# A hybrid decoder layer on eight cores: input load and norms written into the first up pass, finer w_in dependencies, three buffers for the final norm

## The chip, the cores and the metric

The kernel runs on all 8 cores of one Trainium2 chip. Each core takes one prompt of the batch and 16 of the 128 sample rows, with all weights; the cores don't talk to each other. The metric is the time of one execution on the device, in microseconds, of the slowest core.

## The reference

One decoder layer and a final norm. Each core has 2080 rows of width 1024: 16 meta tokens, 16 sample rows, 2048 prompt rows.

```python
h = h + 0.5 * swiglu(rmsnorm(h, n1), w1g, w1u, w1d)        # FFN1, d_ff 2816
u = rmsnorm(h, nm) @ w_in                                  # 3592 columns
q, fz, iv, g, z, xbc, dt_raw = jnp.split(u, SPLITS, axis=-1)
...
xbc_act, conv_buf = causal_conv(xbc, s_conv, conv_w, conv_b)   # width 4, then SiLU
dt = jax.nn.softplus(dt_raw + dt_bias)
...
h = h + jnp.concatenate([o_hg, yz], axis=-1) @ w_out
h = h + 0.5 * swiglu(rmsnorm(h, n2), w2g, w2u, w2d)        # FFN2
...
y_prompt = rmsnorm(hp[:, N_META:], norm_final)
```

`o_hg` comes from a gated linear recurrence (four heads of 128, chunks of 64), `yz` from a state-space scan (eight heads of 64, chunks of 128) on the convolved columns with the step `dt`. The final states are outputs as well.

## The kernel before

The kernel is written in Bass with a small recorder of its own. `Prog.add` and `Prog.dma` append an operation to the list of its engine and note which earlier operations it depends on, by tracking objects `T` (one per buffer); `emit` writes each engine's list in exactly the order in which the Python code made it, with semaphore waits in front. There is no scheduler, but for `flush` in the mixer, which merges two streams by the share of each that is already placed. So the order of the Python code is the order on every engine, and DMA is issued in written order by SP alone. All compute operations carry the line of their helper: `act` L301, `tt` L304, `stt` L307, `ts` L310, `cp` L314 (ACT) and L316 (DVE, POOL), `mm` L319, `tr` L322, `ld` L325.

The hidden state `hT` stays in SBUF, transposed, in float32 (1024 features as 8 x 128 partitions, 2080 columns). The stages, in order:

1. Load (L349 to L359). 17 chunks of x, the first of 32 rows, the others of 128. Each goes by DMA into one of two stage buffers, eight PE transposes bring it into two PSUM banks, ACT copies one half to `hT` and DVE the other. `next_stage` alternates the two stage buffers for everything that is loaded, weights too.
2. `ffn` (L364). Its five column tiles `CT` have 416, 512, 512, 512 and 128 columns. First the norm of all tiles: Square on ACT, eight matmuls with ones on PE, Ln and Exp on ACT, eight scalings on DVE that write `xn`. Then the weights of two pairs of j-blocks are loaded (gate, up, down, 1 MB each, cast to bfloat16 by POOL). Then, for each of 11 j-pairs, all tiles: an up phase of 32 matmuls with Silu on ACT and a product on DVE, and the down phase of the pair before, whose results DVE adds to `hT`. The pass of j-pair 0 has up phases alone; the text calls it the first up pass, and up(i) its phase for tile i.
3. A barrier, then `w_in` (15 blocks of 256 columns) and `w_out` (4) through the two stage buffers, cast by ACT and DVE in turn.
4. `mixer_chunk`, 17 times: norm, projections with `win_b`, convolution on DVE, the two recurrences in merged streams, output projection. Buffers come from an arena (`Buf`); a new one waits for the last users of the memory that it takes. `raw` holds the columns for the convolution, written by two ACT copies. dt is projected behind them (L624 to L628), in a buffer `Bdt`; the second stream transposes it on PE, and DVE copies it (`dt_tok`). Chunk 0 also steps the states of the 16 sample rows.
5. FFN2, the same `ffn`, then per chunk the final norm, transposes back and the store of y.

Of the kernel before, what the change touches and what calls it, by code (L numbers as in the profile page):

```python
# [6 lines left out]
F32 = mybir.dt.float32  # L7
# [222 lines left out]
def _build_body(nc, P, stores, chk):  # L230
# [118 lines left out]
    xrows = [(0, 32)] + [(32 + 128 * i, 128) for i in range(16)]  # L349
    for ci, (r0, n) in enumerate(xrows):  # L350
        st, Tst = next_stage()
        ld(st[0:n, 0:1024], xin[r0:r0 + n, :], Tst, w=[Tst])
        for half in range(2):
            bk = (2 * ci + half) % 8
            for k in range(4):
                c = half * 4 + k
                tr(ps[bk][:, k * 128:k * 128 + n], st[0:n, c * 128:(c + 1) * 128], ident_f[0:n, 0:n], [Tst, Tconst], [Tps[bk]])
            eng = 'act' if half == 0 else 'dve'
            cp(eng, hT[:, half * 4:half * 4 + 4, r0:r0 + n], v3(ps[bk], 4)[:, :, 0:n], [Tps[bk]], [Th[ci]])  # L359

    chk('load')
    CT = [(0, 416), (416, 512), (928, 512), (1440, 512), (1952, 128)]

    def ffn(nk, wg, wu, wd):  # L364
        oo = PH
# [17 lines left out]
        Tsqb = T("sqb"); Trstd = T("rstd"); Ttln = T("tln"); Tsil = [T("sil0"), T("sil1")]  # L383
        for ti, (c0, n) in enumerate(CT):
            hh = hts(c0, n)
            act(sqb[:, :, 0:n], hT[:, :, c0:c0 + n], AF.Square, hh, [Tsqb])
            for c in range(8):
                mm(ps[4][:, 0:n], ones_b, sqb[:, c, 0:n], c == 0, c == 7, [Tsqb, Tconst], [Tps[4]])
            act(tln[:, 0:n], ps[4][:, 0:n], AF.Ln, [Tps[4]], [Ttln], scale=1.0 / D, bias=EPS)
            act(rstd[:, 0:n], tln[:, 0:n], AF.Exp, [Ttln], [Trstd], scale=-0.5)  # L390
            for c in range(8):
                stt('dve', xn[:, c, c0:c0 + n], hT[:, c, c0:c0 + n], nw(nk)[:, c:c + 1], rstd[:, 0:n],
                    ALU.mult, ALU.mult, hh + [Trstd, Tconst], [Txn[ti]])
# [56 lines left out]
        for jp in range(11):  # L450
            for ti in range(len(CT)):
                up_phase(jp, ti)
                if jp > 0:
                    down_phase(jp - 1, ti)
            if jp + 2 < 11:
                wq.append(load_jp(jp + 2))
        for ti in range(len(CT)):
            down_phase(10, ti)

    ffn(0, w1g, w1u, w1d)  # L460
    P.barrier()
# [7 lines left out]
    wout_b = sbat(oo, [128, 8, D], BF16); oo += 16384  # L469
    Twin = T("win"); Twout = T("wout")  # L470
    winv = w_in.rearrange("(c p) n -> p c n", p=128)
    woutv = w_out.rearrange("(c p) n -> p c n", p=128)
    for b in range(15):
        c0 = b * 256
# [3 lines left out]
        ld(sv, winv[:, :, c0:c0 + n], Tst, w=[Tst])  # L478
        cp('act' if b % 2 == 0 else 'dve', win_b[:, :, c0:c0 + n], sv, [Tst], [Twin])
    for b in range(4):  # L480
# [95 lines left out]
    def mixer_chunk(ci):  # L576
# [22 lines left out]
        def proj(col0, nfc, M=128):  # L599
            pb, Tpb = bank()  # L600
            for k in range(nfc):
                for c in range(8):
                    mm(pb[0:M, k * NT:(k + 1) * NT], win_b[:, c, col0 + k * 128:col0 + k * 128 + M], xn_m[:, c, :],
                       c == 0, c == 7, [Twin, Bxn.t], [Tpb])
            return pb, Tpb
# [16 lines left out]
        if first:  # L622
            chk('m0d')
        Bdt = Buf(1536, True)  # L624
        dtT = Bdt.f[0:8, 0:NT]
        pb, Tpb = proj(3584, 1, M=8)
        act(dtT, pb[0:8, 0:NT], AF.Exp, [Tpb, Tconst], [Bdt.t], bias=dtb)
        act(dtT, dtT, AF.Ln, [Bdt.t], [Bdt.t], bias=1.0)  # L628
        if first:
# [3 lines left out]
        for c in range(8):  # L633
            mm(pb[0:NT, :], xn_m[:, c, :], win_b[:, c, 1024:1536], c == 0, c == 7, [Twin, Bxn.t], [Tpb])
        v_tok = Bv.b[0:NT, 0:512]
        cp('act', v_tok, pb[0:NT, :], [Tpb], [Bv.t])
        if first:
            Bvf = Buf(2048, True)
            cp('dve', Bvf.f[0:32, :], pb[0:32, :], [Tpb], [Bvf.t])
        Bxn.free()  # L640

# [173 lines left out]
        n = TS_  # L815
# [158 lines left out]
    oo = PH  # L974
    fsq = sbat(oo, [128, 8, 128], BF16); oo += 2048
    frs = sbat(oo, [128, 128], F32); oo += 512
    fy = sbat(oo, [128, 8, 128], F32); oo += 4096
    Tfsq = T("fsq"); Tfrs = T("frs"); Tfy = T("fy")
# [84 lines left out]
```

How the kernel before makes its waits and increments, by code:

```python
                def run(engine):  # L178
                    seen = {}
                    for op in self.ops[ename]:
                        need = {}
                        for d in op.deps:
                            if d.dma:
                                key = tsem[id(d.dsem)]
                                val = d.dval
                            else:
                                key = engsem[d.eng]
                                val = d.ticket
                            kk = key.num
                            if kk not in need or need[kk][1] < val:
                                need[kk] = (key, val)
                        for kk, (key, val) in need.items():
                            if seen.get(kk, 0) < val:
                                engine.wait_ge(key, val)
                                seen[kk] = val
                        ins = op.fn(engine)
                        if op.dma:
                            ins.then_inc(tsem[id(op.dsem)], 16)
                        elif op.sig:
                            ins.then_inc(engsem[ename], 1)
```

## Time and profile before

| | us |
|---|---|
| median of 2 runs | 2988.07 (2986.88 to 2989.25) |
| the profiled execution | 2987.09 |
| its span, first to last instruction, on the slowest core (core 2) | 2985.5 |
| the spans of the eight cores | 2972.5 to 2985.5 |
| load of x, up to the first norm's Square | 60.8 |
| final norm, from about 2840 on | 145 |

In the profile's rows a start and a length stand in us, then engine, line, operation, output and inputs with shapes, and how many instructions are merged in the row; in brackets how long the engine had been idle and what released it. PE is the matmul engine, PEld its weight load, SPq the queue that issues DMA. In windows, each engine's busy time in the stretch stands with its count of instructions, then the TensorE clock that was granted (1.00 is 2.4 GHz, 0.50 is 1.2 GHz), the DMA engines' share and GB/s. All rows are of core 2.

### The profile page before, as it was taken

The numbers are of one execution on the slowest core, as the hardware profiler recorded it, in microseconds if no ns is written. First come the engines' busy times: TensorE is split into PE (matmuls) and PEld (weight loads), VectorE is DVE, ScalarE is ACT, GpSimd is POOL, SyncE is SP. The second block draws the span as 40 slices with busy tenths as digits, with TensorE's granted clock in tenths as the row PEclk, the third lists the DMA queues.
The fourth block names the chain that finished last, engine by engine and source line by source line (L and its number), as shares of the span: only waits on it lengthen the run. The fifth ranks groups of instructions, "written<-read, shape, count | busy, mean of one in ns | idle before, by whom it ended". The sixth has DMA issues, their size and how long they took to land.

```text
span 2985.5 us, 37613 instructions; the slowest of 8 cores (2972.5 to 2985.5 us)
## 1 busy us (share of the span) xinstructions
PE 1892.4 (63%) x12467; PEld 1126.3 (38%) x12467; DVE 1473.4 (49%) x2936; ACT 625.5 (21%) x1086; POOL 171.7 (6%) x127
## 2 busy tenths in 40 slices
PE   4799999980345455555544555555547999999833
PEld 3334444430223344444444444444423444444322
DVE  2555555561543444444444444444445555556643
ACT  2210101102100323333333332323323101010022
POOL 0101010000121000000000000000002010100000
PEclk7899999995555666666666666666658999999955
DMA  5312121008232000000000000000013121210011
GB/s 171 111 43 85 43 83 45 15 1 239 61 116 68 1 1 1 1 1 1 1 1 1 1 1 1 1 1 1 1 36 120 50 80 48 67 61 15 1 51 64
DMA packets 111667, 126.17 MB, mean 42 GB/s; under 512 B 4195, under 2 KB 101475, under 8 KB 111462
## 3 DMA queue, kind: packets, MB, share of 16 engines
q1 hardware_dynamic: 111478, 123.78, 13.1%
q8 instruction: 103, 1.69, 0.2%
q14 instruction: 86, 0.70, 0.1%
HBM read 106.25 MB, written 17.64 MB: 41 GB/s over the span
## 4 chain that ended last, share of the span: by engine, by line
PE 47%; DVE 28%; issue 11%; DMA 7%; ACT 5%; DVEq 1%; POOL 1%; ACTq 0%; SPq 0%; POOLq 0%
PE ps L319 45%; DVE t L307 19%; DVE t L304 6%; ACT t L301 4%; PE ps L322 2%; DVE t L310 2%; DMA t<-w_in 2%; DVEq L194 1%; DMA ssm_s<-t 1%; DMA t<-xin 1%; DMA t<-s_ssm 1%; ACT L301 1%; DMA hg_s<-t 1%; POOL t L304 1%; DMA t<-s_hg 1%
## 5 line engine op out<-in xcount | busy, mean ns | idle before, releaser
L319 PE MATMUL ps<-t,t 128*128 128x128 bf16 (+9 forms) x11750 | 1787.4, 309 | 880.7 <-DVE t L304 396.6
L319 PEld LDWEIGHTS ps<-t,t 128*128 128x128 bf16 (+5 forms) x11750 | 1040.3, 120 | 1597.0 <-issue 1182.9
L307 DVE SCALAR_TENSOR_TENSOR t<-ps,t 128x512 f32<-128x512 f32 (+2 forms) x880 | 519.3, 591 | 97.8 <-DVE t L307 24.7
L301 ACT ACTIVATE t<-ps 128x512 f32<-128x512 f32 (+5 forms) x453 | 218.0, 482 | 1180.1 <-PE ps L319 1169.5
L304 DVE TENSOR_TENSOR t<-t,ps 128x512 bf16<-128x512 f32 (+3 forms) x338 | 208.3, 616 | 505.8 <-PE ps L319 497.5
L307 DVE SCALAR_TENSOR_TENSOR t<-t,t,t 128x128 f32<-128x128 f32 (+5 forms) x784 | 307.8, 393 | 149.3 <-ACT t L301 69.7
L301 ACT ACTIVATE t<-t 128x512 f32<-128x512 f32 (+11 forms) x348 | 199.2, 593 | 375.7 <-DVE t L304 182.8
L304 DVE TENSOR_TENSOR t<-t,t 128x512 f32<-128x512 f32 (+5 forms) x377 | 207.0, 575 | 94.0 <-POOL t L304 53.9
L304 DVE TENSOR_TENSOR t<-ps,t 128x512 f32<-128x512 f32 (+5 forms) x184 | 100.9, 557 | 198.6 <-PE ps L319 151.5
L322 PE MATMUL ps<-t,t 128*128 128x128 f32 (+6 forms) x551 | 119.2, 358 | 117.9 <-DVE t L307 79.0
L316 POOL CAST t<-t 128x2048 bf16<-128x2048 f32 x66 | 125.9, 1922 | 952.3 <-PE ps L319 742.3
L310 DVE TENSOR_SCALAR t<-t,t 128x128 f32<-128x128 f32 (+2 forms) x145 | 49.2, 339 | 256.8 <-PE ps L319 168.2
L301 ACT ACT_TABLE_LOAD x73 | 93.7, 1283 | 267.9 <-PE ps L319 124.2
L322 PEld LDWEIGHTS ps<-t,t 128*128 128x128 f32 (+6 forms) x551 | 82.7, 180 | 153.0 <-issue 150.8
L314 ACT COPY t<-ps 128x512 f32<-128x512 f32 (+4 forms) x118 | 64.3, 545 | 326.3 <-PE ps L322 256.4
L319 PE MATMUL ps<-t 128*64 128x64 bf16 (+2 forms) x166 | 36.4, 260 | 90.6 <-DVE t L304 90.6
L314 ACT CAST t<-t 128x512 bf16<-128x512 f32 (+2 forms) x60 | 48.2, 803 | 205.6 <-DMA t<-w_in 86.0
L316 POOL COPY t<-t 128x24 f32<-128x24 f32 (+1 forms) x20 | 9.0, 452 | 1341.3 <-DVE t L307 1224.1
L316 DVE COPY t<-ps 128x8 f32<-128x8 f32 (+5 forms) x92 | 35.7, 388 | 93.0 <-PE ps L322 73.2
L319 PEld LDWEIGHTS ps<-t 128*64 128x64 bf16 (+2 forms) x166 | 19.3, 132 | 104.9 <-issue 103.9
L316 DVE CAST t<-t 128x2048 bf16<-128x2048 f32 (+1 forms) x11 | 11.5, 1045 | 81.9 <-DMA t<-w_in 55.5
L304 POOL TENSOR_TENSOR t<-t,t 128x512 f32<-128x512 f32 x32 | 33.8, 1059 | 123.2 <-DMA t<-s_hg 57.4
(16 smaller groups left out, 77.8 us busy)
## 6 DMA issues: line engine op xcount, KB each, us to landing
t<-w_in SPq DMA_DIRECT2D x14, 1024.0 KB, 7.4
t<-w1g SPq DMA_DIRECT2D x11, 1024.0 KB, 7.7
t<-w1u SPq DMA_DIRECT2D x11, 1024.0 KB, 5.6
t<-w1d SPq DMA_DIRECT2D x11, 1024.0 KB, 5.7
t<-w2g SPq DMA_DIRECT2D x11, 1024.0 KB, 7.2
t<-w2u SPq DMA_DIRECT2D x11, 1024.0 KB, 5.4
t<-w2d SPq DMA_DIRECT2D x11, 1024.0 KB, 4.9
t<-xin SPq DMA_DIRECT2D x16, 512.0 KB, 4.2
```

The lines of the kernel that those rows point to most:

```text
L194: engine.wait_ge(key, val)
L301: P.add('act', lambda e: e.activation(out=out, in_=in_, func=func, bias=bias, scale=scale), r, w)
L304: P.add(eng, lambda e: e.tensor_tensor(out=out, in0=a, in1=b, op=op), r, w)
L307: P.add(eng, lambda e: e.scalar_tensor_tensor(out=out, in0=a, scalar=sc, in1=b, op0=op0, op1=op1), r, w)
L310: P.add(eng, lambda e: e.tensor_scalar(out=out, in0=a, scalar1=s1, scalar2=s2, op0=op0, op1=op1), r, w)
L314: P.add('act', lambda e: e.copy(out=out, in_=in_), r, w)
L316: P.add(eng, lambda e: e.tensor_copy(out=out, in_=in_), r, w)
L319: P.add('pe', lambda e: e.matmul(out, lhsT, rhs, start=start, stop=stop), r, w)
L322: P.add('pe', lambda e: e.transpose(out, in_, idn), r, w)
```

## The change

- The load of x is no longer a stage. `load_chunk` holds its body, with PSUM banks 4 to 7 alone. `ffn` takes a `prep`, which for FFN1 loads the chunks of one tile. Before the weights are loaded, `ffn` prepares and normalises tile 0; in the pass of j-pair 0 it does so for tile i+1 right behind the up phase of tile i. FFN2 does the norms in the same way, without loads.
- `Twin` becomes one tracking object per block of `w_in`, each projection depends on its blocks, and the blocks are loaded in another order.
- In `mixer_chunk` the projection of dt, with its Exp and Ln, moves from in front of the v projection to behind the convolution and its three Silus. The norm output `Bxn` is freed there and no longer before the convolution's buffers are taken.
- The final norm has three sets of `fsq`, `frs`, `fy` in turn.

```diff
-    for ci, (r0, n) in enumerate(xrows):
+    def load_chunk(ci):
+        r0, n = xrows[ci]
         st, Tst = next_stage()
...
-            bk = (2 * ci + half) % 8
+            bk = 4 + (2 * ci + half) % 4
...
+    TILE_CHUNKS = [[0, 1, 2, 3], [4, 5, 6, 7], [8, 9, 10, 11], [12, 13, 14, 15], [16]]
+
+    def prep_x(ti):
+        for ci in TILE_CHUNKS[ti]:
+            load_chunk(ci)
+
+    def ffn(nk, wg, wu, wd, prep=None):
...
-        for ti, (c0, n) in enumerate(CT):
+        def norm_tile(ti):
+            c0, n = CT[ti]
             hh = hts(c0, n)
...
+        if prep is not None:
+            prep(0)
+        norm_tile(0)
         wq = [load_jp(0), load_jp(1)]
...
                 up_phase(jp, ti)
                 if jp > 0:
                     down_phase(jp - 1, ti)
+                elif ti + 1 < len(CT):
+                    if prep is not None:
+                        prep(ti + 1)
+                    norm_tile(ti + 1)
...
-    ffn(0, w1g, w1u, w1d)
+    ffn(0, w1g, w1u, w1d, prep=prep_x)
...
-    Twin = T("win"); Twout = T("wout")
+    Twin = [T("win%d" % b) for b in range(15)]; Twout = T("wout")
...
-    for b in range(15):
+    for b in [2, 3, 0, 1, 6, 7, 8, 9, 10, 11, 12, 13, 14, 4, 5]:
...
+            wts = [Twin[b] for b in range(col0 // 256, (col0 + (nfc - 1) * 128 + M - 1) // 256 + 1)]
...
-                       c == 0, c == 7, [Twin, Bxn.t], [Tpb])
+                       c == 0, c == 7, wts + [Bxn.t], [Tpb])
...
-        Bdt = Buf(1536, True)
-        dtT = Bdt.f[0:8, 0:NT]
-        pb, Tpb = proj(3584, 1, M=8)
-        act(dtT, pb[0:8, 0:NT], AF.Exp, [Tpb, Tconst], [Bdt.t], bias=dtb)
-        act(dtT, dtT, AF.Ln, [Bdt.t], [Bdt.t], bias=1.0)
...
-        Bxn.free()
...
         cp('pool', raw[:, :, 0:3], raw[:, :, TS_:TS_ + 3], [Traw], [Traw])
+        Bdt = Buf(1536, True)
+        dtT = Bdt.f[0:8, 0:NT]
+        pb, Tpb = proj(3584, 1, M=8)
+        act(dtT, pb[0:8, 0:NT], AF.Exp, [Tpb, Tconst], [Bdt.t], bias=dtb)
+        act(dtT, dtT, AF.Ln, [Bdt.t], [Bdt.t], bias=1.0)
+        Bxn.free()
...
+    for i in range(3):
+        a = sbat(oo, [128, 8, 128], BF16); oo += 2048
+        b_ = sbat(oo, [128, 128], F32); oo += 512
+        c_ = sbat(oo, [128, 8, 128], F32); oo += 4096
+        fbufs.append((a, b_, c_, T("fsq%d" % i), T("frs%d" % i), T("fy%d" % i)))
     for ci, (r0, n) in enumerate(xrows):
         hh = [Th[ci]]
+        fsq, frs, fy, Tfsq, Tfrs, Tfy = fbufs[ci % 3]
```

How instructions stand on the engines is shown at three places. On PE, at the end of the load and the start of FFN1, before; t_48 and t_49 are the two stage buffers, t_60 the squares, t_50 the normalised `xn`, t_53 and t_54 gate and up weights:

```order
L322 MATMUL ps<-t_44,t_49 128x128 x8
L322 MATMUL ps<-t_44,t_48 128x128 x8
L319 MATMUL ps<-t_60,t_46 128x416 x8
L319 MATMUL ps<-t_60,t_46 128x512 x24
L319 MATMUL ps<-t_60,t_46 128x128 x8
L319 MATMUL ps<-t_50,t_53 128x416 x8
L319 MATMUL ps<-t_50,t_54 128x416 x8
```

The same place with the change:

```order
L322 MATMUL ps<-t_44,t_49 128x128 x8
L319 MATMUL ps<-t_60,t_46 128x416 x8
L319 MATMUL ps<-t_50,t_53 128x416 x8
L319 MATMUL ps<-t_50,t_54 128x416 x8
L319 MATMUL ps<-t_50,t_53 128x416 x8
L319 MATMUL ps<-t_50,t_54 128x416 x8
L322 MATMUL ps<-t_44,t_48 128x128 x8
L322 MATMUL ps<-t_44,t_49 128x128 x8
L322 MATMUL ps<-t_44,t_48 128x128 x8
L322 MATMUL ps<-t_44,t_49 128x128 x8
L319 MATMUL ps<-t_60,t_46 128x512 x8
L319 MATMUL ps<-t_50,t_53 128x512 x8
```

The transposes of tile 1's four chunks and its eight norm matmuls now stand between up(0) and up(1). In the queue of SP, at the same place, before (t_44, t_45 are constants):

```order
L325 DMA t_48<-xin 32x1024
L325 DMA t_49<-xin 128x1024
L325 DMA t_48<-xin 128x1024
L325 DMA t_49<-xin 128x1024
L325 DMA t_48<-xin 128x1024
```

and with the change:

```order
L325 DMA t_48<-xin 32x1024
L325 DMA t_49<-xin 128x1024
L325 DMA t_48<-xin 128x1024
L325 DMA t_49<-xin 128x1024
L325 DMA t_48<-w1g 128x8x256
L325 DMA t_49<-w1u 128x8x256
L325 DMA t_48<-w1d 128x2x1024
L325 DMA t_49<-w1g 128x8x256
L325 DMA t_48<-w1u 128x8x256
L325 DMA t_49<-w1d 128x2x1024
L325 DMA t_48<-xin 128x1024
L325 DMA t_49<-xin 128x1024
```

Six weight blocks now stand between the fourth chunk of x and the fifth. On ACT, in a mixer chunk, from the raw copies on, before; t25 is `raw`, t691 dt, t694 v, t695 and t697 the convolution's two accumulators, t683 the forget gate:

```order
L314 COPY t25_67<-ps2 128x4x128
L314 COPY t25_67<-ps3 128x4x128
L301 ACTIVATE t691_733<-ps4,t3_45 8x128
L301 ACTIVATE t691_733<-t691_733 8x128
L314 CAST t694_736<-ps5 128x512
L301 ACTIVATE t699_741<-t695_737 128x512
L301 ACTIVATE t702_744<-t697_739 128x512
L301 ACTIVATE t702_744<-t695_737 128x512
L301 ACTIVATE t683_725<-t683_725 128x512
```

and with the change, where dt is t701, v t692 and the accumulators t693 and t695:

```order
L314 COPY t25_67<-ps2 128x4x128
L314 COPY t25_67<-ps3 128x4x128
L314 CAST t692_734<-ps4 128x512
L301 ACTIVATE t697_739<-t693_735 128x512
L301 ACTIVATE t700_742<-t695_737 128x512
L301 ACTIVATE t700_742<-t693_735 128x512
L301 ACTIVATE t701_743<-ps5,t3_45 8x128
L301 ACTIVATE t701_743<-t701_743 8x128
L301 ACTIVATE t683_725<-t683_725 128x512
```

Exp and Ln of dt have moved from in front of v's cast to behind the three Silus. DVE's order behind the convolution is the same in both: the first product of the forget gate, then the copy of the transposed dt, then the gate's next operations and the scan. In the final norm only the buffers differ, not the order.

## Rows read from the trace of the kernel before

**Rows 1.** Windows: norms ahead of FFN1, then its first up pass.

```profile
60.80:99.70 38.90, 13.55 (x34) 4.13 (x33) 26.16 (x27) 19.22 (x14) 12.59 (x6) 0.59 0.72 215
99.70:131.30 31.60, 31.58 (x169) 15.97 (x170) 13.47 (x24) 6.93 (x13) 0.30 (x1) 0.91 0.00 1
```

**Rows 2.** Timeline: two copies to hT in the load of x, DVE.

```profile
22.98 0.69 DVE L316 COPY t<-ps 128x512 f32<-128x512 f32 x1 [2.07 <-PE ps L322]
...
28.81 0.69 DVE L316 COPY t<-ps 128x512 f32<-128x512 f32 x1 [1.83 <-PE ps L322]
```

**Rows 3.** Timeline: first weight DMA, norms, the last Silu of the first up pass.

```profile
58.48 0.38 SPq L325 DMA_DIRECT2D t<-w1g  x1
...
60.82 2.98 ACT L301 ACTIVATE t<-t 128x3328 bf16<-128x3328 f32 x1
...
68.23 8.90 DVE L307 SCALAR_TENSOR_TENSOR t<-t,t,t 128x416 bf16<-128x416 f32 x8 [6.33 <-ACT t L301]
...
77.28 4.14 ACT L301 ACTIVATE t<-t 128x512 f32<-128x512 f32 x2 [1.49 <-DVE t L307]
...
86.24 2.37 POOL L316 CAST t<-t 128x2048 bf16<-128x2048 f32 x1 [1.63 <-DMA t<-w1d]
...
90.04 6.74 DVE L307 SCALAR_TENSOR_TENSOR t<-t,t,t 128x512 bf16<-128x512 f32 x8 [0.88 <-ACT t L301]
...
93.59 3.57 PE L319 MATMUL ps<-t,t 128*128 128x512 bf16 x8 [8.54 <-ACT t L301]
...
130.95 0.28 ACT L301 ACTIVATE t<-ps 128x128 f32<-128x128 f32 x1 [0.62 <-PE ps L319]
```

**Rows 4.** Chain that ended last, FFN1: start, length, what.

```profile
611.57 7.51 PE ps L319 x34
```

**Rows 5.** Windows of PE: busy, granted clock, DMA share, GB/s.

```profile
103.70:105.70 2.00, 2.00 (x8) 0.60 0.00 0
...
2272.00:2273.00 1.00, 1.00 (x6) 0.61 0.07 16
```

**Rows 6.** Timeline of ACT: last cast of w_out on it, chunk 0's norm.

```profile
748.07 1.90 ACT L314 CAST t<-t 128x2048 bf16<-128x2048 f32 x1 [6.47 <-DMA t<-w_out]
...
751.08 1.28 ACT L301 ACT_TABLE_LOAD   x1 [0.60 <-PE ps L319]
```

**Rows 7.** Timeline of ACT: first Square and last Silu, FFN2's norms and up pass.

```profile
2230.56 2.98 ACT L301 ACTIVATE t<-t 128x3328 bf16<-128x3328 f32 x1 [14.51 <-DMA conv_p<-t]
...
2301.16 0.28 ACT L301 ACTIVATE t<-ps 128x128 f32<-128x128 f32 x1 [0.62 <-DVE t L304]
```

**Rows 8.** Timeline: one mixer chunk, from the second raw copy to the scan.

```profile
1459.06 0.59 ACT L314 COPY t<-ps 128x512 f32<-128x512 f32 x1 [1.20 <-PE ps L319]
...
1460.96 0.36 ACT L301 ACTIVATE t<-ps,t 8x128 f32<-8x128 f32 x1
...
1461.59 0.35 DVE L310 TENSOR_SCALAR t<-t,t 128x128 f32<-128x128 f32 x1 [15.28 <-PE ps L319]
...
1461.86 0.20 PE L322 MATMUL ps<-t,t 8*128 8x8 f32 x1 [0.52 <-ACT t L301]
...
1475.95 1.35 ACT L301 ACTIVATE t<-t 128x512 bf16<-128x512 f32 x2 [5.18 <-DVE t L307]
...
1476.37 0.16 DVE L316 COPY t<-ps 128x8 f32<-128x8 f32 x1
...
1478.64 0.17 DVE L316 COPY t<-ps 128x8 f32<-128x8 f32 x1 [0.19 <-PE ps L319]
...
1479.96 1.22 DVE L700 TENSOR_TENSOR_SCAN t<-t,t 128x512 f32<-128x512 f32 x1 [1.15 <-ACT t L301]
```

**Rows 9.** Timeline of ACT in the final norm: copy, next Square, next copy.

```profile
2852.71 0.58 ACT L314 COPY t<-ps 128x512 f32<-128x512 f32 x1 [5.04 <-PE ps L322]
2853.19 1.06 ACT L301 ACTIVATE t<-t 128x1024 bf16<-128x1024 f32 x1
...
2861.20 0.59 ACT L314 COPY t<-ps 128x512 f32<-128x512 f32 x1 [4.97 <-PE ps L322]
```

More of the change, by code:

```diff
@@ L359, in _build_body @@
             cp(eng, hT[:, half * 4:half * 4 + 4, r0:r0 + n], v3(ps[bk], 4)[:, :, 0:n], [Tps[bk]], [Th[ci]])
-    chk('load')
     CT = [(0, 416), (416, 512), (928, 512), (1440, 512), (1952, 128)]
-    def ffn(nk, wg, wu, wd):
+    TILE_CHUNKS = [[0, 1, 2, 3], [4, 5, 6, 7], [8, 9, 10, 11], [12, 13, 14, 15], [16]]
[3 more added lines that the diff above has]
+    def ffn(nk, wg, wu, wd, prep=None):
         oo = PH
@@ L478, in _build_body @@
         ld(sv, winv[:, :, c0:c0 + n], Tst, w=[Tst])
-        cp('act' if b % 2 == 0 else 'dve', win_b[:, :, c0:c0 + n], sv, [Tst], [Twin])
+        cp('act' if b % 2 == 0 else 'dve', win_b[:, :, c0:c0 + n], sv, [Tst], [Twin[b]])
     for b in range(4):
@@ L633, in mixer_chunk @@
         for c in range(8):
-            mm(pb[0:NT, :], xn_m[:, c, :], win_b[:, c, 1024:1536], c == 0, c == 7, [Twin, Bxn.t], [Tpb])
+            mm(pb[0:NT, :], xn_m[:, c, :], win_b[:, c, 1024:1536], c == 0, c == 7, [Twin[4], Twin[5], Bxn.t], [Tpb])
         v_tok = Bv.b[0:NT, 0:512]
@@ L974, in _build_body @@
     oo = PH
[L975 to L978, printed above, removed]
+    fbufs = []
+    for i in range(3):
[3 more added lines that the diff above has]
+        fbufs.append((a, b_, c_, T("fsq%d" % i), T("frs%d" % i), T("fy%d" % i)))
     for ci, (r0, n) in enumerate(xrows):
         hh = [Th[ci]]
+        fsq, frs, fy, Tfsq, Tfrs, Tfy = fbufs[ci % 3]
         act(fsq[:, :, 0:n], hT[:, :, r0:r0 + n], AF.Square, hh, [Tfsq])
```

## The prediction

> **What bounds the kernel now.** I read the page's slices first, then windows at the edges that the change touches, then each edge's timeline. From 60.8 to 99.7 us PE is busy 13.6 of 38.9 us: these are the norms ahead of the first FFN, and nothing of the FFN runs yet. Behind them comes the first pass of up phases (five column tiles of j-pair 0), 31.6 us with PE full, DVE busy 13.5 and DMA at 0 [rows 1]. The second FFN repeats both. So the two norm passes, and the load ahead of the first, are time in which PE stands, and the question is whether the new order fills it.
>
> In the load stage the third 128-row chunk of x is copied out at 22.98 + 0.69 = 23.7, the one that uses the same stage buffer next at 28.81: a pair of chunks takes 5.8 to 6.0 [rows 2].
>
> **Part 1: load and norms move into the first up pass.** The view that decides is the order. PE takes its matmuls as written: up(0), then the transposes of four chunks, then the eight norm matmuls of tile 1, then up(1). Up(1) needs the xn that DVE makes from these norm matmuls. So PE has no up work while tile 1 is loaded and normalised, and the transposes of tile 1 can't start while up(0) runs. Only DMA into two stage buffers goes ahead, and these carry six weight blocks first. The overlap is a chain: up, load, norm, up. I add it up.
>
> Prefix: x0 to x3 are there at 23.7, where the first Square stood at 60.8. Norm of tile 0 took from 60.82 to 68.23 + 8.90, so 16.3, two POOL weight casts in it, as now [rows 3]. Up(0) starts at about 40.1.
>
> An up phase is 32 matmuls. At full rate 34 of 512 columns took 7.51, so 0.22 each; eight at half rate took 3.57, 0.45 each [rows 3, 4]. The granted clock averaged 0.60 from 103.7 to 105.7 and 0.61 from 2272 to 2273: the step from 0.50 (1.2 GHz) to 1.00 (2.4 GHz) came near 105.3 and 2272.8, about 5.6 and 2.8 us after PE began its burst behind a gap [rows 5]. Half of that is lost, 1.4 to 2.8, mean 2.1. Up of 512 columns: 32 x 0.22 + 2.1 = 9.1, I take 9.0; of 416 8.0; of 128 3.2, at half rate. Bounds of the first: 7.0 and 14. The Trainium skill, "TensorE: Matmul & The Clock Gate", section "HAM oscillation — how this bites in real kernels", says that bursts of matmuls between waits for DMA start slow every time. It speaks against this change, and the trace agrees; a sum without it would be 8 x 2.1 = 17 us lower.
>
> x4 to x7: the second stage buffer comes free when POOL has cast the last weight of j-pair 1, which ended at 86.24 + 2.37, 30.1 after the first weight DMA at 58.48 [rows 3]. That DMA now goes out at about 20.1, so x5 can be fetched from 50.2; with 3.7 for a load, 1.9 for its eight transposes and the 6.0 per pair the last copy ends near 62.3, 14.1 after up(0) ended at 48.2. For tiles 2 and 3 two chunks lie ready: 6.0 + 2.6 + 1.9 + the copy's tail is 11.1.
> Norm of a 512-column tile with nothing beside it: Square to first scaling was 7.41 at 416 columns; 512 lengthen Square by 0.5, the matmuls by 0.6, Ln and Exp by 0.2: 8.7. Scalings 6.74, hand-over 0.14: 15.5 [rows 3]. New in it: Silu and Ln alternate now, so Ln gets a table load of 1.28, and this stands behind the wait for PE, not under it (751.08, released by PE) [rows 6]. 16.8. Before, a good part lay beside the neighbour tile's scalings. Tile 4 (128 columns): load 2.8, norm 8.0 (a 128-wide one takes 8.0 from Square to the copy out [rows 9], less 1.3 for transposes, plus 1.3), up 3.2.
> Sum: 23.7 + 16.3 + 8.1 + 14.1 + 16.8 + 9.0 + 2 x (11.1 + 16.8 + 9.0) + 14.0 = 175.8. Before, the last Silu of the pass ended at 131.2 [rows 3]. **+44.6.**
>
> **FFN2** has the same order without loads. Before: Square at 2230.56, last Silu of the pass ends 2301.4: 70.9 [rows 7]. After: 16.3 + 8.1; then per tile norm and up, where Square follows the last Silu some 1.0 ahead of up's end, so the gap is 15.6: 3 x (15.6 + 9.0); then 7.0 + 3.2. In all 108.4, **+37.5.**
>
> **Part 2: w_in's dependencies and load order.** The first projection needs xn_m, whose Square sits on ACT behind the cast of w_out at 748.07 (the norm's Ln with its table load follows at 751.08) [rows 6]. ACT and DVE keep the written order, so no projection starts before the weights are cast, whatever it depends on. Nothing is gained. One block is cast by ACT (1.90) instead of DVE, which is quicker at it: **+0.7**, an estimate; 0 and +2 bound it.
>
> **Part 3: dt moved behind the convolution**, in each mixer chunk [rows 8]. Gain: conv's first accumulator lay in the memory of xn, so conv on DVE waited for the last projection matmul, to 1461.59 (released by PE). Xn is freed later now, the accumulator lies elsewhere, and conv needs only the second raw copy, 1459.06 + 0.59 + 0.05 = 1459.70: 1.89 earlier. Loss: DVE's second instruction behind conv copies the transposed dt. It stood at 1476.37, with dt ready long before. Now, in the clock of before: the last Silu ends at 1477.30, a table load and gap take 1.30, Exp to the end of the transpose 1.10 (1460.96 to 1462.06), to DVE 0.18: 1479.88, 3.51 late, with the whole forget gate's work behind it. The scan then waits for the copy of the column sums, 1478.64 + 3.51 + 0.17 = 1482.32 against 1479.96: 2.36 late. Net +0.47 x 16 = **+7.5.** Bounds: the gain alone, -30; the loss alone, +38. I take both, as each has its row. Chunk 0 has the same loss once without conv's lead: **+1.5**, between -1.9 and +5. Two table loads per chunk go, off the path.
>
> **Part 4: three sets of buffers for the final norm.** ACT's next Square starts at 2853.19, on the heels of the copy at 2852.71 + 0.58; the next copy comes at 2861.20, after 4.97 of waiting for PE [rows 9]. Square never waited for a buffer but for its place behind the copy, which stays: **0**, -2 to +1. The Trainium skill, "Trainium Kernel Development and Optimization", section "Best Practices", advises double-buffering for performance; this row shows no wait for a buffer. What it would be worth if it bit is a rival below.
>
> **Total.** 44.6 + 37.5 + 0.7 + 7.5 + 1.5 = 91.8. The profiled execution took 2987.1 (span 2985.5), 1.0 under the median 2988.1; 2987.1 + 91.8 = 3078.9. I predict 3079, 3.0% slower.
>
> **Rivals.**
> *Conv's lead is free*: dt's late copy doesn't hold DVE. The mixer gives -30 for +7.5: 3042. For: the scan waited for ACT anyway. Against: the copy is second in DVE's queue. 12%.
> *Conv doesn't start sooner*, another wait takes the old one's place: +38 for +7.5: 3110. 9%.
> *The final norm pipelines*: if its 4.97 of waiting shrank by 4.0 in 17 chunks: -68, 3011. Against: Square's place. 7%.
> *Not slower, the overlap is real*: the place is the first pass of each FFN. Between up phases I have put 97 us in FFN1 (14.1 + 16.8 + 2 x 27.9 + 10.8) and 54 in FFN2. Were they run beside the up phases, FFN1's pass would be paced by loads of 11 per tile and end near 121, FFN2's near 2290: total near 2976. It turns where 92 of these 151 us, 61%, are hidden. For: in the up pass DMA is at 0 and DVE idle over half, so there is room [rows 1]. Against: PE's written order. 6%.
> That the change doesn't do what it says is half of the forecast itself: it overlaps DMA and nothing else.
>
> **How the numbers follow.** The forecast has 66%; its own range is 3060 to 3100, by the clock in the up phases and the loads. For 8 in 10 the range reaches down past the first rival and up to the second: 3036 to 3112. About 2% is what a measurement of this kernel can tell from no change, so slower begins at 3048: forecast, second rival and half of the first, 0.81. Within 2%: the other half, the third, and half of the fourth, 0.16. Faster 0.03.
>
> **What would show it.** First FFN: up(1) begins near 79, the pass ends near 176, each gap ahead of an up phase ends with DVE's scalings, and granted clock is well under the 1.00 that the pass had. Second FFN: the pass takes about 108. A mixer chunk: conv is released by ACT's copy, DVE idles some 3 us behind its first product after conv, two table loads fewer, the length nearly the same. Final norm: 8.5 per chunk. I am wrong if up matmuls of tile 1 stand beside the load of tile 2, if a mixer chunk changes by over 1 us, or if the final norm gets shorter.

## The result and the profile after

The changed kernel takes 3090.2 us (median of 11 runs) where the kernel before takes 2989.5 (10 runs beside them). The ratio is 1.033, 95% interval 1.030 to 1.036: slower, as forecast, and 11 us above the 3079 that the prediction names, inside its range. The profiled execution took 3075.7, +88.6 against that of before; the sum had said +91.8. The 11 us above the forecast are not in the profiled execution, and e12, the same kernel again, has a median of 3078.9; where they lie no trace shows. (The comparisons leave disturbed runs out.)

The page's head and its one row on table loads, of the changed kernel:

```profile
span 3074.0 us, 37348 instructions; the slowest of 8 cores (3059.1 to 3074.0 us)
...
L301 ACT ACT_TABLE_LOAD x55 | 70.6, 1283 | 255.4 <-PE ps L319 244.0
```

The rows ahead of the prediction are of core 2, which was the slowest then; those below are of core 0, the slowest now. To keep such differences between cores out, I cut the trace of all eight cores into stages and took the median of each over the cores. The first row is the sum of two such medians, load and pass; the median of the pass's end itself is 130.6 before and 171.0 now.

| stage, us | before | after | difference | forecast |
|---|---|---|---|---|
| start to the end of FFN1's first up pass | 130.5 | 170.4 | +39.9 | +44.6 |
| rest of FFN1 | 537.2 | 535.6 | -1.6 | 0 |
| w_in and w_out to chunk 0's Square | 78.1 | 79.0 | +0.9 | +0.7 |
| mixer, 17 chunks | 1480.2 | 1487.3 | +7.1 | +9.0 |
| FFN2's norms and first up pass | 70.4 | 107.7 | +37.3 | +37.5 |
| rest of FFN2 | 535.2 | 540.6 | +5.4 | 0 |
| final norm | 148.3 | 148.0 | -0.3 | 0 |

**FFN1.** The windows of the first up pass, cut at the edges of its up phases (columns as in [rows 1]):

```profile
24.00:40.70 16.70, 2.93 (x8) 1.02 (x8) 8.29 (x8) 4.04 (x3) 6.25 (x4) 1.00 0.84 246
40.70:49.40 8.70, 8.57 (x32) 3.86 (x32) 0.59 (x1) 2.32 (x3) 4.30 (x3) 1.00 0.89 277
49.40:80.50 31.10, 9.47 (x39) 6.72 (x40) 9.36 (x13) 8.47 (x8) 1.06 (x1) 0.62 0.26 87
80.50:89.30 8.80, 8.77 (x34) 3.81 (x35) 0.69 (x1) 2.48 (x3) 0.00 (x0) 0.80 0.00 0
89.30:115.90 26.60, 8.50 (x39) 5.52 (x38) 9.46 (x13) 8.47 (x8) 0.00 (x0) 0.66 0.22 79
115.90:125.80 9.90, 9.84 (x34) 4.04 (x35) 0.69 (x1) 2.48 (x3) 0.00 (x0) 0.72 0.01 2
125.80:151.60 25.80, 7.84 (x39) 4.90 (x39) 9.47 (x13) 8.47 (x8) 0.00 (x0) 0.68 0.32 102
151.60:160.70 9.10, 9.09 (x34) 3.88 (x35) 0.69 (x1) 2.48 (x3) 0.00 (x0) 0.78 0.00 0
```

PE is full in four short windows and holds transposes and norm matmuls in the long ones between them: gap, up, gap, up. The granted clock of 1.00 in the window of up(0) (40.70 to 49.40) can't be right, since its 32 matmuls of 416 columns took 8.57, where the rate of [rows 4] makes it 5.7; I leave it. The three later up phases read 0.80, 0.72 and 0.78, where the pass of [rows 1] had 0.91. In one gap (timeline, from the load of tile 1 to its up phase):

```profile
54.95 3.64 PE L322 MATMUL ps<-t,t 128*128 128x128 f32 x16 [3.65 <-DMA t<-xin]
...
61.06 1.94 PE L322 MATMUL ps<-t,t 128*128 128x128 f32 x8 [2.47 <-DMA t<-xin]
...
63.11 0.69 DVE L316 COPY t<-ps 128x512 f32<-128x512 f32 x1 [3.65 <-PE ps L322]
...
63.90 3.62 ACT L301 ACTIVATE t<-t 128x4096 bf16<-128x4096 f32 x1 [1.07 <-DVE t L316]
...
70.93 1.28 ACT L301 ACT_TABLE_LOAD   x1 [3.42 <-PE ps L319]
...
73.65 6.74 DVE L307 SCALAR_TENSOR_TENSOR t<-t,t,t 128x512 bf16<-128x512 f32 x8 [9.85 <-ACT t L301]
...
80.53 8.76 PE L319 MATMUL ps<-t,t 128*128 128x512 bf16 x32 [9.68 <-DVE t L307]
```

The steps release one another: DMA, transposes, copy, Square, norm matmuls, table load and Ln, Exp, scalings, up (the norm matmuls and the Exp stand in rows left out here). Of tile 1 only DMA stands beside up(0): its first copy comes at 50.96, 1.6 behind it, and no transpose, norm matmul or scaling of it runs before up(0) has ended. The last Silu of the pass:

```profile
173.28 0.28 ACT L301 ACTIVATE t<-ps 128x128 f32<-128x128 f32 x1
```

**FFN2.** The second up phase on PE and the last Silu of the pass, 107.7 after the pass's first Square at 2277.80:

```profile
2318.05 9.56 PE L319 MATMUL ps<-t,t 128*128 128x512 bf16 x32 [9.79 <-DVE t L307]
...
2385.20 0.28 ACT L301 ACTIVATE t<-ps 128x128 f32<-128x128 f32 x1 [0.20 <-PE ps L319]
```

**A mixer chunk**, the place of [rows 8]:

```profile
1502.85 0.59 ACT L314 COPY t<-ps 128x512 f32<-128x512 f32 x1 [1.20 <-PE ps L319]
...
1503.54 0.35 DVE L310 TENSOR_SCALAR t<-t,t 128x128 f32<-128x128 f32 x1 [13.44 <-ACT t L314]
...
1519.34 1.28 ACT L301 ACT_TABLE_LOAD   x1
1520.63 0.36 ACT L301 ACTIVATE t<-ps,t 8x128 f32<-8x128 f32 x1
...
1521.88 0.17 DVE L316 COPY t<-ps 128x8 f32<-128x8 f32 x1 [3.47 <-PE ps L322]
...
1524.11 1.23 DVE L715 TENSOR_TENSOR_SCAN t<-t,t 128x512 f32<-128x512 f32 x1
```

Conv now follows ACT's copy by 0.10 where it followed by 1.94. But DVE stands idle 3.47 behind its first product, for the late dt. From the copy's end to the scan it was 20.31; it is 20.67: both halves of Part 3 are there and all but cancel.

**Final norm**, the place of [rows 9]:

```profile
2941.44 0.59 ACT L314 COPY t<-ps 128x512 f32<-128x512 f32 x1 [4.96 <-PE ps L322]
2941.92 1.06 ACT L301 ACTIVATE t<-t 128x1024 bf16<-128x1024 f32 x1
...
2949.99 0.59 ACT L314 COPY t<-ps 128x512 f32<-128x512 f32 x1 [5.08 <-PE ps L322]
```

Square still starts on the heels of the copy, and a chunk takes 8.55, with three sets of buffers as with one.

### The profile page after: what moved, and what is told of

Its sections match the earlier page's. It is cut to its first block, busy times and chain, and to the rows that moved or that the text cites. A ratio compares the mean times of both kernels' runs of the same rounds, so it can differ in the third digit from the quotient of the medians.

```text
span 3074.0 us, 37348 instructions; the slowest of 8 cores (3059.1 to 3074.0 us)
## 1 busy us (share of the span) xinstructions
PE 1900.6 (62%) x12383; PEld 1129.1 (37%) x12467; DVE 1463.9 (48%) x2936; ACT 605.1 (20%) x1068; POOL 170.9 (6%) x127
## 3 DMA queue, kind: packets, MB, share of 16 engines
q1 hardware_dynamic: 111478, 123.78, 12.8%
## 4 chain that ended last, share of the span: by engine, by line
PE 45%; DVE 27%; issue 11%; DMA 7%; ACT 7%; DVEq 1%; POOL 1%; ACTq 0%; SPq 0%; POOLq 0%
PE ps L319 43%; DVE t L307 18%; DVE t L304 6%; ACT t L301 5%; PE ps L322 2%; DMA t<-w_in 2%; DVE t L310 2%; DVEq L194 1%; ACT L301 1%; DMA t<-s_ssm 1%; DMA ssm_s<-t 1%; ACT t L314 1%; DMA hg_s<-t 1%; DMA t<-s_hg 1%; DMA t<-xin 1%
## 5 line engine op out<-in xcount | busy, mean ns | idle before, releaser
L319 PE MATMUL ps<-t,t 128*128 128x128 bf16 (+10 forms) x11666 | 1801.5, 311 | 723.3 <-DVE t L307 260.8
L319 PEld LDWEIGHTS ps<-t,t 128*128 128x128 bf16 (+6 forms) x11750 | 1046.3, 120 | 1451.9 <-issue 1053.5
L307 DVE SCALAR_TENSOR_TENSOR t<-t,t,t 128x128 f32<-128x128 f32 (+5 forms) x784 | 298.6, 381 | 200.1 <-ACT t L301 111.9
L301 ACT ACT_TABLE_LOAD x55 | 70.6, 1283 | 255.4 <-PE ps L319 244.0
```

Of the source, the lines that this page charges most:

```text
L301: P.add('act', lambda e: e.activation(out=out, in_=in_, func=func, bias=bias, scale=scale), r, w)
L307: P.add(eng, lambda e: e.scalar_tensor_tensor(out=out, in0=a, scalar=sc, in1=b, op0=op0, op1=op1), r, w)
L319: P.add('pe', lambda e: e.matmul(out, lhsT, rhs, start=start, stop=stop), r, w)
```

## The experiments

All but the last start from the kernel before, and all keep the whole computation. The differences in us are the measured ratio applied to 2988, with its 95% interval. Medians of the stages over eight cores. The mixer's stage is 1474.4 to 1482.2 even in kernels that leave the mixer alone, so a few us there show nothing by themselves:

| kernel | ratio (95%) | us | FFN1 pass end | mixer | FFN2 pass | final |
|---|---|---|---|---|---|---|
| before | 1 | | 130.5 | 1480.2 | 70.4 | 148.3 |
| e1 FFN order alone | 1.024 (1.018 to 1.030) | +72 | 171.7 | 1475.4 | 105.6 | 148.1 |
| e2 dt alone | 1.004 (1.001 to 1.008) | +13 | 130.2 | 1487.1 | 70.3 | 148.9 |
| e3 w_in and buffers | 0.996 (0.993 to 0.999) | -13 | 130.8 | 1472.6 | 70.6 | 147.8 |
| e4 xn freed late | 0.995 (0.990 to 0.999) | -16 | 129.8 | 1457.8 | 70.2 | 149.0 |
| e5 norms alone | 1.024 (1.023 to 1.026) | +73 | 167.5 | 1474.4 | 108.8 | 148.0 |
| e6 final order, 3 sets | 0.981 (0.978 to 0.983) | -58 | 130.5 | 1479.4 | 69.9 | 79.1 |
| e7 final order, 1 set | 0.990 (0.988 to 0.993) | -29 | 130.7 | 1479.2 | 70.0 | 113.8 |
| e8 merged overlap | 1.006 (1.004 to 1.008) | +18 | 134.8 | 1477.1 | 89.0 | 149.2 |
| e9 load beside norms | 1.003 (0.998 to 1.008) | +9 | 128.5 | 1482.2 | 70.3 | 148.5 |
| e10 three edits | 0.969 (0.967 to 0.971) | -93 | 128.0 | 1455.8 | 70.7 | 79.8 |
| e11 control | 0.9995 (0.998 to 1.001) | -1 | 131.0 | 1478.2 | 70.4 | 148.2 |
| e12 change again | 1.031 (1.024 to 1.039) | +94 | 170.3 | 1488.2 | 107.7 | 147.9 |

**e1: the FFN order alone.**

```diff
                 up_phase(jp, ti)
                 if jp > 0:
                     down_phase(jp - 1, ti)
+                elif ti + 1 < len(CT):
+                    if prep is not None:
+                        prep(ti + 1)
+                    norm_tile(ti + 1)
```

> Edit alone: load and norms of tile ti+1 written behind up(ti) of j-pair 0, in both FFNs; nothing else of the change. Theory (chain: up, load, norm, up, in PE's written order): first pass of FFN1 ends near 171 to 176 instead of 131, that of FFN2 takes near 108 instead of 71; +77 to +82, so 3065 to 3071. Rival 'the mixer or the long body of the FFNs carries a good part': this kernel gains only +40 to +60. Rival 'overlap is real and something else costs': about 2976.

+72 (54 to 89), and both passes are about as long as in the whole change. This one edit is most of the slowdown: its two passes grew by 41 and 35 us.

**e5: only the norms between the up phases**, the load of x ahead of all, as before.

```diff
                     down_phase(jp - 1, ti)
+                elif ti + 1 < len(CT):
+                    if prep is not None:
+                        prep(ti + 1)
+                    norm_tile(ti + 1)
...
     ffn(0, w1g, w1u, w1d)
```

No `prep` is passed, so its two lines do nothing here.

> Takes the load out of the new order: all of x is loaded first, as before, and only the norms of tiles 1 to 4 stand behind up(ti) of j-pair 0, in both FFNs. Theory (the norms between up phases cost, the load moved is worth little either way): first pass of FFN1 ends near 169 instead of 131 (+38), FFN2 +37.5, total +70 to +76 by the size that the FFN order alone showed (+76): 3057 to 3064. Against the FFN order with the load in it (pass end 171.8), this tells what the load costs there: some 3 us. Rival 'the load between the up phases is what costs': FFN1's pass ends near 140, total +45.

FFN1's pass ends at 167.5, the total is e1's. So it is the norms that cost; the load put between up phases adds 171.7 - 167.5 = 4.2 (3.2 by the medians of the ends), for all the 37 us that it seemed to hide (first Square at 23.7 in place of 60.5).

**e2: dt alone**, its projection, Exp and Ln and the free of xn behind the convolution.

```diff
         cp('pool', raw[:, :, 0:3], raw[:, :, TS_:TS_ + 3], [Traw], [Traw])
+        Bdt = Buf(1536, True)
+        dtT = Bdt.f[0:8, 0:NT]
+        pb, Tpb = proj(3584, 1, M=8)
+        act(dtT, pb[0:8, 0:NT], AF.Exp, [Tpb, Tconst], [Bdt.t], bias=dtb)
+        act(dtT, dtT, AF.Ln, [Bdt.t], [Bdt.t], bias=1.0)
+        Bxn.free()
```

> Edit alone: dt's projection, Exp and Ln, and the free of xn with them, written behind the convolution. Theory (conv 1.89 earlier, scan 2.36 late by the copy of the transposed dt): +0.47 x 16 + 1.5 = +9, about 2998; conv's first product released by ACT's copy, DVE idle near 3 us behind the first product after conv. Rival 'conv's lead is free': -30, 2959. Rival 'conv no sooner': +38, 3027.

+13 (3 to 23) in time, +7 to +9 in the mixer's stage (against before and against e11): the theory, and the stage's 1487.1 lies above all the untouched ones. The two rivals at -30 and +38 are out. The table under e4 resolves it per chunk.

**e4: the lead without the loss**, dt in its old place.

```diff
-        Bxn.free()
...
         cp('pool', raw[:, :, 0:3], raw[:, :, TS_:TS_ + 3], [Traw], [Traw])
+        Bxn.free()
```

> Takes conv's lead without dt's loss: dt stays where it was in before, only the free of xn's memory is written behind the convolution, so that conv's first accumulator lies elsewhere. Theory (the two halves of Part 3 are separate and add): conv starts 1.89 earlier and all behind it follows, -30 in 16 chunks, about 2958. Rival 'the lead is not on the path' (something else holds the scan or the chunk's end): 0, 2988. Rival 'the lead is given back in part, ACT paces conv': -10 to -20.

-16 in time, -20 to -22 in the stage: between theory and rival. Conv does start 1.8 sooner behind the matmuls, so where does the rest go? I split the 15 stretches between the Squares of chunks 1 to 16 on each core into three parts: the burst of 72 matmuls on PE that writes the output projection of one chunk and the norm of the next, the burst of some 208 projection matmuls behind it, and all the rest. Means over 15 stretches and 8 cores:

| kernel | stretch, us | burst of 72 | burst of 208 | rest |
|---|---|---|---|---|
| before | 77.98 | 5.64 | 15.04 | 57.31 |
| e11 control | 77.88 | 5.62 | 14.94 | 57.31 |
| e4 xn freed late | 76.55 | 6.05 | 15.07 | 55.42 |
| e2 dt alone | 78.31 | 5.77 | 14.80 | 57.74 |
| change | 78.29 | 5.73 | 14.78 | 57.79 |

The rest shrinks by 1.89: conv's whole lead arrives in every chunk, and e10 has it again (55.47). In the kernels with an untouched mixer the rest is 57.18 to 57.31. What is given back is in the burst of 72, +0.41 per stretch, and it goes by the clock. Here are four such bursts (timeline), first two neighbours on core 0 of e4, then two on core 1 of before, and after them windows inside the bursts in the same order, two for each of e4's and one for each of before's. The granted clock stands behind POOL's column:

```profile
1650.01 5.60 PE L319 MATMUL ps<-t,t 128*128 128x128 bf16 x72 [2.13 <-DVE t L304]
...
1725.62 6.98 PE L319 MATMUL ps<-t,t 128*128 128x128 bf16 x72 [2.13 <-DVE t L304]
```

```profile
1197.23 4.18 PE L319 MATMUL ps<-t,t 128*128 128x128 bf16 x72 [2.13 <-DVE t L304]
...
1273.30 6.01 PE L319 MATMUL ps<-t,t 128*128 128x128 bf16 x72 [2.20 <-DVE t L304]
```

```profile
1651.00:1653.00 2.00, 2.00 (x22) 2.00 (x20) 0.00 (x0) 0.00 (x0) 0.00 (x0) 0.50 0.00 0
...
1653.00:1655.00 2.00, 2.00 (x39) 2.00 (x36) 0.69 (x1) 0.00 (x0) 0.00 (x0) 0.99 0.04 8
...
1729.00:1731.00 2.00, 2.00 (x21) 2.00 (x20) 0.69 (x1) 0.00 (x0) 0.00 (x0) 0.50 0.00 0
...
1731.00:1733.00 2.00, 1.60 (x24) 1.43 (x21) 0.67 (x1) 0.28 (x1) 0.00 (x0) 0.87 0.00 0
...
1197.00:1199.00 2.00, 1.77 (x32) 1.80 (x33) 0.08 (x1) 0.14 (x1) 0.00 (x0) 1.00 0.00 0
...
1275.00:1277.00 2.00, 2.00 (x22) 2.00 (x21) 0.02 (x1) 0.00 (x0) 0.00 (x0) 0.50 0.00 0
```

In e4, PE begins both bursts behind an equal gap at clock 0.50, is granted 1.00 some 3.0 us later in the one and 5.6 later in the other, and the burst ends 1.4 later. In before, 12 of 112 bursts behind a full chunk start at 1.00 and take 4.2, nearly all others some 6.0; e4 has none of 4.2, and its bursts of 5.6 and 7.0 mostly take turns. This makes the two lengths of a chunk, one by its dt's Exp to the next: in before 1.5 of 15 per core are short (76.0) and 13.5 long (78.5), in e4 7.6 (75.8) and 7.4 (77.8). So the lead is worth 1.9 per chunk, and the clock takes 0.4 of it back. Why e4 never gets a burst at full clock I can't say from these runs.

**e3: the small edits**, names and order of w_in, three sets of buffers.

```diff
-    Twin = T("win"); Twout = T("wout")
+    Twin = [T("win%d" % b) for b in range(15)]; Twout = T("wout")
...
+        fsq, frs, fy, Tfsq, Tfrs, Tfy = fbufs[ci % 3]
```

> Edits alone: a name per block of w_in and the new load order, and three sets of buffers in the final norm. Theory (neither wait was for these): +0.7 for the weights, 0 for the buffers, 2989 to 2991; chunk 0's Square no earlier than before, 8.5 to 8.7 us per chunk in the final norm. Rival 'buffers bite': final norm -68. Rival 'the dependency split bites': chunk 0's first projection several us earlier, total below 2985.

No gain shows in the two stages: w_in to chunk 0's Square 79.7 (+1.6, where kernels that leave this stage alone have 78.0 to 80.1), final norm 147.8 (-0.5). Yet the timed runs are 13 us faster (4 to 22). The profiled execution, at 2995.5, doesn't have that gain: on four of its cores one FFN body took 547.8 to 551.5, where all its others took 524.6 to 537.7. The mixer, whose projections now wait by block, is 7.6 shorter in it, which is within the spread of untouched mixers.

**e11: a control**, before with one empty marker call less.

```diff
     P.barrier()
-    chk('ffn1')
```

> Before again, without one empty marker call: the same instructions. Tells how far two builds of one program lie apart. Theory (the -12 of the small edits lies in the long FFN bodies that no edit touches, and differs from build to build or chip to chip): within 12 us of before either way, and the bodies of the FFNs differ by 5 to 10 between cores. Rival 'the small edits truly gain 12': control within 3 us of before, bodies equal.

-1 (-5 to +2): a second build of the same instructions runs alike, though its cores' FFN1 bodies span 530.9 to 539.0. By time this is the rival's answer; by bodies it is the theory's. So this one rebuild gives no sign that e3's 13 us are spread between builds, and no stage of e3's profile shows them as its edit's. Their cause stays open.

**e6 and e7: the final norm in another order.** Three sets of buffers, and one.

```diff
+    for ci in range(18):
+        if ci < 17:
+            fin_scale(ci, fin_norm(ci))
+        if ci > 0:
+            fin_out(ci - 1)
```

In e7 it is `fin_norm(ci)`, `fin_out(ci - 1)`, `fin_scale(ci)`.

> Before, with three sets of buffers in the final norm and the order turned: Square, matmuls, Ln, Exp and scalings of chunk i+1 are written ahead of the transposes, copies and store of chunk i. Theory (the buffers did nothing because ACT's Square stood behind the copy in ACT's written order): 8.5 us per chunk fall to 4.5 to 5.5, final stage 148 to 85 to 95, total -50 to -62. Rival 'the final stage is held by something else, such as the store or DVE': under -15.

> The same turned order with one set of buffers (Square, matmuls, Ln, Exp of chunk i+1, then transposes and copies of chunk i, then the scalings of i+1). Theory (order matters more than buffers): 6 to 6.5 us per chunk, -35 to -42; three buffers add some 20 more once the order allows it. Rival 'buffers are needed for any gain': under -10.

ACT in e6, copy to copy:

```profile
2837.00 0.59 ACT L314 COPY t<-ps 128x512 f32<-128x512 f32 x1 [1.18 <-DVE t L307]
2837.48 1.06 ACT L301 ACTIVATE t<-t 128x1024 bf16<-128x1024 f32 x1
...
2841.60 0.58 ACT L314 COPY t<-ps 128x512 f32<-128x512 f32 x1 [1.13 <-DVE t L307]
```

4.6 per chunk where it was 8.5; the stage shrinks by 69, the time by 58 (51 to 65). With the turned order and one set it shrinks by 34.5. The changed kernel has three sets in the old order: 0. So order alone gives half. The other half came with three sets, which also let e6 write the scalings ahead of the copies; how much of it is the buffers' and how much this place's, no run parts. The Trainium skill, "Trainium Kernel Development and Optimization", section "Best Practices", advises to double-buffer for performance; the runs agree with it under the turned order and show nothing of it under the written one.

**e8: the overlap that the change names, with an order to match.** Norm of tile ti+1, load of ti+2 and its Square are merged instruction by instruction into up(ti).

```diff
+                P.stream = S1
                 up_phase(jp, ti)
...
+                P.stream = S2
...
+                if ti + 1 < len(CT):
+                    norm_rest(ti + 1)
+                if ti + 2 < len(CT):
+                    if prep is not None:
+                        prep(ti + 2)
+                    norm_sq(ti + 2)
+                P.stream = None
+                P.flush([S1, S2])
```

> The overlap that the change names, with the order to match: beside up(ti) of j-pair 0 the matmuls, Ln, Exp and scalings of tile ti+1, the load of tile ti+2 and its Square are merged in one by one; the weights of j-pair 1 are fetched later, so that x comes first. Theory (it is PE's written order that made the change slow, while DMA, DVE and ACT have room): first pass of FFN1 ends at 105 to 120 instead of 131, that of FFN2 takes 66 to 76; total -10 to -30, 2957 to 2977. Rival 'engines have no room, merged norms slow the up phases': FFN1's pass ends after 140, total +10 or more.

+18 (13 to 23): better than the change by some 75 to 80, still slower than before. The total is as the rival had it (+10 or more), while both passes (134.8 in FFN1, 89.0 in FFN2) lie outside what was said of them. ACT in one tile of FFN2:

```profile
2270.06 1.28 ACT L301 ACT_TABLE_LOAD   x1 [8.35 <-PE ps L319]
2271.36 0.60 ACT L301 ACTIVATE t<-ps 128x512 f32<-128x512 f32 x1
2271.97 1.28 ACT L301 ACT_TABLE_LOAD   x1
2273.26 0.60 ACT L301 ACTIVATE t<-ps 128x512 f32<-128x512 f32 x1
2273.88 1.28 ACT L301 ACT_TABLE_LOAD   x1
2275.17 0.63 ACT L301 ACTIVATE t<-t 128x512 f32<-128x512 f32 x1
2275.82 1.28 ACT L301 ACT_TABLE_LOAD   x1
2277.11 0.60 ACT L301 ACTIVATE t<-ps 128x512 f32<-128x512 f32 x1
```

The merge alternates Ln, Silu, Exp, Silu, with a table load of 1.28 ahead of each: Exp comes 3.8 behind Ln, DVE's scalings of 6.74 follow, and up(ti+1) waits for them. A tile takes 20.0 (from 2270.06 to 2290.06), where before, norms and pass together took (38.9 + 31.6) / 2080 x 512 = 17.4 per 512 columns, one after the other. My reading is that two chains which need each other's result once per tile don't overlap by being merged, and that the norm would have to end before its up phase begins; no run with fewer table loads parts the loads' cost from that of the chain.

**e9: load beside norms**, in FFN1 alone.

```diff
+                P.stream = S1
+                norm_tile(ti)
+                P.stream = S2
+                if ti + 1 < len(CT):
+                    prep(ti + 1)
+                P.stream = None
+                P.flush([S1, S2])
```

> Another pairing of the same work: in FFN1 the norm of tile ti is merged one by one with the load of tile ti+1, and the whole up pass stays behind all norms; FFN2 as before. Theory (DMA-bound load and ACT/DVE-bound norms have room beside each other, and PE has next to nothing to do for either, so nothing that PE needs at full clock is cut up): norms end near 85 instead of 99.7, the first up pass keeps its 31 us and ends near 115 to 122 instead of 131; total -9 to -16. Rival 'PE's written order hurts here too' (norm matmuls behind transposes that wait for DMA): pass end at 128 or later, total 0 or slower.

The pass ends at 128.5, 2 sooner, and the time doesn't show it (ratio 0.998 to 1.008). The rival is right. PE and ACT in e9, one tile:

```profile
72.25 1.94 PE L322 MATMUL ps<-t,t 128*128 128x128 f32 x8 [3.23 <-DMA t<-xin]
...
81.06 0.58 PE L319 MATMUL ps<-t,t 128*128 128x512 bf16 x1 [6.87 <-ACT t L301]
```

```profile
57.77 3.62 ACT L301 ACTIVATE t<-t 128x4096 bf16<-128x4096 f32 x1 [2.70 <-DVE t L316]
...
77.30 3.62 ACT L301 ACTIVATE t<-t 128x4096 bf16<-128x4096 f32 x1 [3.29 <-DVE t L316]
```

The transposes wait for DMA, and behind them the next norm's matmul waits 6.87 for its Square, with the next tile's transposes queued behind it. Square comes every 19.5: the two latencies add once more.

**e10: e4, e6 (three sets) and e9 together.**

```diff
-        Bxn.free()
...
+        Bxn.free()
...
+            fin_scale(ci, fin_norm(ci))
+        if ci > 0:
+            fin_out(ci - 1)
```

> Three edits on before: xn freed behind the convolution (measured -17), three sets of buffers with the turned order in the final norm (measured -57), load merged with norms (e9, -9 to -16). Theory (they lie in separate stages and add): -83 to -90, 2898 to 2905. Rival 'the granted clock takes part of it back': above 2915.

2893.3 us, -93 (86 to 100): faster than both kernels. Its stages are about those of the parts: -2.5, -24, -69. The parts' times add to only -16 - 58 + 9 = -65, the changes of their stages to -93.6; the stages are the better guide.

**e12: the change again.**

> The whole change again, beside the same runs of before as the three others. The parts alone add up to +77 (76 + 14 - 12), the whole gave +101 in its medians. Theory (the stages that the change touches add to +85 to +90, the rest is the spread of the FFN bodies): +80 to +100 here. Rival 'the parts hurt each other': +101 again and a touched stage longer than in the kernels with one part.

+94 (72 to 115). Both passes, the mixer and the final norm are as in the first profile and in e1 and e2 (w_in to chunk 0's Square is 81.1), so no stage shows that the parts hurt each other. The parts' times add to 72 + 13 - 13 = 72, the touched stages to 41 + 35 + 7 + 2 = 85, and in the whole change to 40 + 37 + 7 + 1 = 85; the difference between the two ways of adding lies inside the intervals of e1, e2 and e3.

## Why the prediction was right

**Part 1, FFN1: +44.6, measured +39.9.** The chain is the one that was added up, and e5 and e1 show it as the cause. On core 0, with the forecast in brackets: first Square 24.0 (23.7), norm 16.7 (16.3), up(0) 8.6 (8.1); gap 31.2 (30.9), of it 14.5 (14.1) of load and 16.6 (16.8) of norm; up 8.8, 9.9, 9.1 (9.0); gaps 26.6 and 25.8 (27.9); the tail 12.9 (14.0). The end came at 173.6 on this core against 175.8 and at 170.4 in the median. What was mis-sized is the load: on this core the gaps of tiles 2 and 3 were 1.3 and 2.1 shorter, and in tile 2 the last copy ended 9.5 behind the up phase, where I had put 11.1. Over the eight cores, from the end of an up phase to the next Square, the load took 12.8, 9.3 and 9.1 in the mean, where 14.1 and twice 11.1 were put: -5.1, all of the miss of 4.7.

**FFN2: +37.5, measured +37.3**, without loads and so without that error. The clock's share, 9.0 for an up phase at a mean start-up loss of 2.1, held as a mean in FFN1: up(1) to up(3) took 9.0 over the eight cores, singly 8.3 to 10.0; in FFN2 they took 9.4. In both FFNs the first microsecond of each of them read 0.50 on every core, and the whole of FFN1's three read 0.80, 0.72 and 0.78 on core 0. By that, the trace agrees with the rule of the Trainium skill, "TensorE: Matmul & The Clock Gate", section "HAM oscillation — how this bites in real kernels", that bursts of matmuls between waits start slow each time.

**Part 2: +0.7, measured +0.9.** That the two agree is luck: the control has +1.6 here and e12 +3.0, so a term of 0.7 can't be seen. What stands is that no gain came: the Square of chunk 0 still follows the last cast of w_out on ACT, in the changed kernel on core 0 at 791.76 behind a cast that ended at 791.67. **Part 4: 0, measured -0.3**, and e6 and e7 show the reason (order) by taking it away.

**Part 3: +7.5 and +1.5, measured +7.1.** Both halves are in the trace: conv 1.84 sooner behind the copy, DVE idle 3.47, the scan 0.36 later for the 0.47 forecast. By the table under e4 the part of a stretch outside the two bursts grew by 0.48, just the 0.47 that was put, and e2 gives 0.43: 7.2 over 15 stretches. Two terms of the total were put otherwise. The bursts, which the sum left as they were, gave back 0.17 per stretch (-2.5), and chunk 0 grew by 2.9 instead of 1.5. That these cancel, so that the total fits as well, is luck.

**The table loads** went from 73 to 55: two fewer in each of 17 chunks, 16 more in the FFNs. They stand behind the wait for PE, as said.

**The rivals' prices** were tested too. *The final norm pipelines*, -68: e6's stage gave -69. *Conv's lead is free*, -30: e4 shows the lead itself at 1.89 a chunk, as priced, and the clock gives 0.4 of it back, so that the stage gained 20 to 22. *The overlap is real*, 2976: this price was wrong. With an order that allows it the kernel is at +18, and by e8's rows the price left out the table loads and that norm and up form one chain.

## What to carry to other kernels

A load or norm written between two bursts of matmuls isn't overlapped with them: on engines that take their work in written order it cuts one full burst into several, each with a start at half clock and a wait ahead. Add the chain through the written order before believing in an overlap; buffers helped here only once the order let the next tile start (three sets gave 0 us in the old order; the turned order gave 34.5 with one set and 69 with three). Don't interleave work on ACT that needs two tables: in e8 that was four loads, 5.1 us, per tile. And where PE works in short bursts, measure a gain outside them and look at the clock in them apart.

## What the runs showed of the hardware that was not expected

**The clock's phase makes chunks of two lengths.** The same 72 matmuls behind a gap of 2.1 took 4.2, 5.6, 6.0 or 7.0 us, by when the clock rose; whole chunks took 76 or 78.5. Conv's lead of 1.8 was worth its full 1.9 outside these matmuls and 1.4 with them.

**The granted clock isn't full in steady work.** In the long FFN bodies, where PE is never idle for long, the same j-pair takes 49.3 to 52.0 us. Core 2 of the changed kernel, two windows of one j-pair each, and two short ones in the second:

```profile
2433.00:2482.00 49.00, 44.84 (x240) 20.27 (x238) 29.02 (x50) 5.17 (x10) 5.63 (x3) 1.00 0.20 63
2681.00:2732.00 51.00, 46.57 (x239) 20.72 (x237) 29.02 (x50) 4.66 (x9) 5.63 (x3) 0.97 0.18 58
2724.00:2729.00 5.00, 3.64 (x48) 2.73 (x46) 4.12 (x10) 0.56 (x2) 2.98 (x2) 1.00 0.01 3
2730.00:2733.00 3.00, 3.00 (x10) 1.37 (x9) 0.53 (x2) 0.52 (x1) 0.00 (x0) 0.50 0.99 385
```

PE needs 46.57 for what took 44.84, at a mean granted clock of 0.97 instead of 1.00. It isn't evenly lower: the clock drops to 0.50 for a few microseconds, at most once per j-pair, though in the 5 us ahead of the drop PE was idle only for gaps of up to 0.6 (it was busy 3.64). The number of such drops gives the length of a body. I counted them in the traces of both kernels and all experiments, in 210 of the 224 FFN bodies (the other 14, of e3, e6, e9 and e12, were lengthened by something else as well): those with 3 drops took 528.7 us in the mean, with 5 532.1, with 7 535.7, with 10 540.0, so about 1.6 each. In the rest of FFN2, before has 5 to 7 drops on its cores, the changed kernel 10 on seven of eight, e12 3 to 9. That is the +5.4 there (only +1.4 in e12), and it isn't shown to be the change's doing. What decides whether a drop comes in a j-pair these runs don't show.
